# Quadrant scores of two heads, down tiles cut by output half, and the first two gate/up tiles abreast in eight pieces

## The edit

The first two gate/up tiles become two tiles that hold four chunks of the input for two gate and two up blocks each. They arrive in eight pieces, one beside each chunk of x; TensorE takes each piece in three groups of four products as its parts come, into four banks. The token sums come ahead of the last chunk, the norm's factor is spread behind the gate of the third tile, whose sums have banks of their own, and the spreads of positions and lambda move behind the fourth tile. The warm-up has 18 products in place of 14.

Queries are held without zero halves; the scores of two heads are eight products of 64 rows by 64 columns, in the four quadrants of the array, and the second map of odd heads lies in the first 64 rows. The order of maxima, weights and taps on VectorE follows it.

Each down2 tile holds four chunks for one output half: five tiles of the first half, one that holds two chunks of both, five of the second. The first half is copied, folded, added, gained, squared and reduced while tiles of the second come.

```diff
@@ -108,7 +108,7 @@
 HI_BUFS = 3
-WARM_UP = 14
+WARM_UP = 18
 FIRST = 4
...
@@ -116,9 +116,20 @@
+def down2_parts(i):
+    turn = FC // 4
+    if i == turn:
+        return [(b, c) for b in range(2) for c in range(4 * turn, FC)]
+    return [(i // (turn + 1), 4 * (i % (turn + 1)) + k) for k in range(4)]
+DOWN2_TURN = FC // 4
 def tile_plan():
-    plan = [("gu1", c) for c in range(GROUP)]
+    plan = [("first", t) for t in range(2)] + [("gu1", c) for c in range(2, GROUP)]
     for g in range(len(GROUPS)):
...
@@ -271,7 +282,8 @@
         op_a = at("op_a", top[0], [P, DC, OWN])
-        qd_cos, qd_sin = more("qd_cos", [P, HEADS, 2 * OWN]), more("qd_sin", [P, HEADS, 2 * OWN])
+        qd_cos, qd_sin = more("qd_cos", [P, HEADS, OWN]), more("qd_sin", [P, HEADS, OWN])
+        top[0] += 2 * KB
         h_own = more("h_own", [P, DC, OWN])
...
@@ -398,9 +411,17 @@
-        def first_piece(p):
-            return slice(p * TILE // FIRST, (p + 1) * TILE // FIRST)
+        def first_piece(c):
+            return slice(c % FIRST * T, (c % FIRST + 1) * T)
+        def first_landed(c):
+            return w_landed[RAW_SLOT[c // FIRST]] if c % FIRST == FIRST - 1 else w_first[c]
+        def gu_bank(i, j):
+            return (6 if i == 2 else 2 * (i % 2)) + j
...
@@ -451,15 +472,15 @@
             sp.dma_start(par[:, :], columns).then_inc(par_landed, 16)
-            for p in range(FIRST):
-                sp.dma_start(hT[:, 2 * p:2 * p + 2, :], x_view[:, 2 * p:2 * p + 2, :]).then_inc(x_landed[p], 16)
-                cols = first_piece(p)
-                landed = w_first[p] if p < FIRST - 1 else w_landed[0]
-                sp.dma_start(w_raw[0][:, cols], weights[0][:, cols]).then_inc(landed, 16)
-            for n in range(1, N_TILES):
+            for c in range(DC):
+                sp.dma_start(hT[:, c, :], x_view[:, c, :]).then_inc(x_landed[c], 16)
+                cols = first_piece(c)
+                sp.dma_start(w_raw[RAW_SLOT[c // FIRST]][:, cols],
+                             weights[c // FIRST][:, cols]).then_inc(first_landed(c), 16)
+            for n in range(2, N_TILES):
                 load(n)
-                if n == 1:
+                if n == 2:
                     sp.dma_start(const[:, :], constants).then_inc(const_landed, 16)
...
@@ -581,18 +609,18 @@
             def after(kind, i, n):
-                if kind == "gu1":
-                    if i == 0:
-                        column_root(0)
-                        act.wait_ge(r_spread, 1)
-                        act.activation(r_bc[:, :], bank[:, 4, :], ACT.Copy).then_inc(r_copied, 1)
+                if kind == "first" and i == 1:
+                    column_root(0)
+                    act.wait_ge(r_spread, 1)
+                    act.activation(r_bc[:, :], bank[:, 4, :], ACT.Copy).then_inc(r_copied, 1)
+                    gate_up(0)
+                    gate_up(1)
+                elif kind == "gu1":
+                    gate_up(i)
+                    if i == GROUP - 1:
                         act.wait_ge(pos_lam_spread, 2)
-                        act.activation(lam_exp, bank[:, 6, 0:2], ACT.Exp).then_inc(lam_exped, 1)
-                    act.wait_ge(gate_scaled, i + 1)
-                    act.activation(gate[:, i % 2, :], gate[:, i % 2, :], ACT.Silu).then_inc(silu_done, 1)
-                    act.wait_ge(hidden_done, i + 1)
-                    act.activation(h_hi[:, i % H_SLOTS, :], hf[:, i % 2, :], ACT.Copy).then_inc(h_hi_done, 1)
+                        act.activation(lam_exp, bank[:, 4, 0:2], ACT.Exp).then_inc(lam_exped, 1)
                     if i == FC - 4:
...
@@ -723,17 +752,15 @@
             act.wait_ge(par_landed, 16)
-            for p in range(FIRST):
-                act.wait_ge(x_landed[p], 16)
-                for c in (2 * p, 2 * p + 1):
-                    gained_hi(c, G_FFN1)
-                cols = first_piece(p)
-                act.wait_ge(w_first[p] if p < FIRST - 1 else w_landed[0], 16)
-                act.activation(w_hi[0][:, cols], w_raw[0][:, cols], ACT.Copy).then_inc(w_hi_act, 1)
-                for c in (2 * p, 2 * p + 1):
-                    if c in SQUARED:
-                        square(c)
-            hi_part(1)
+            for c in range(DC):
+                act.wait_ge(x_landed[c], 16)
+                gained_hi(c, G_FFN1)
+                cols = first_piece(c)
+                act.wait_ge(first_landed(c), 16)
+                act.activation(w_hi[HI_SLOT[c // FIRST]][:, cols], w_raw[RAW_SLOT[c // FIRST]][:, cols],
+                               ACT.Copy).then_inc(w_hi_act, 1)
+                if c in SQUARED:
+                    square(c)
             for n, tile in enumerate(PLAN):
...
@@ -847,6 +872,23 @@
+            def gate_up(i, n):
+                b = i % 2
+                dve.wait_ge(gate_sum, i + 1)
+                dve.tensor_tensor(gate[:, b, :], bank[:, gu_bank(i, 0), :], r_bc[:, :], ALU.mult).then_inc(gate_scaled, 1)
+                if i == 0:
+                    dve.wait_ge(first_up, 1)
+                else:
+                    dve.wait_ge(w_used, n + 1)
+                dve.tensor_tensor(up[:, b, :], bank[:, gu_bank(i, 1), :], r_bc[:, :], ALU.mult).then_inc(up_scaled, 1)
+                dve.wait_ge(silu_done, i + 1)
+                dve.wait_ge(up_scaled, i + 1)
+                dve.tensor_tensor(hf[:, b, :], gate[:, b, :], up[:, b, :], ALU.mult).then_inc(hidden_done, 1)
+                dve.wait_ge(h_hi_done, i + 1)
+                dve.tensor_tensor(h_lo[:, i % H_SLOTS, :], hf[:, b, :], h_hi[:, i % H_SLOTS, :].bitcast(F32),
+                                  ALU.subtract).then_inc(h_lo_done, 1)
             def keys(h):
...
@@ -864,14 +906,9 @@
                                       each(ang[:, OWN0:T], HEADS), ALU.mult).then_inc(q_parts, 1)
-                dve.wait_ge(consts_set, 4)
                 dve.wait_ge(q_parts, 4)
-                for a in range(2):
-                    part, cols = slice(a * HD, (a + 1) * HD), slice(a * OWN, (a + 1) * OWN)
-                    dve.tensor_tensor(qd_cos[part, :, cols], q_part[part, 0, :, :], q_part[part, 1, :, :],
-                                      ALU.add).then_inc(q_set, 1)
-                    dve.tensor_tensor(qd_sin[part, :, cols], q_part[part, 2, :, :], q_part[part, 3, :, :],
-                                      ALU.subtract).then_inc(q_set, 1)
+                dve.tensor_tensor(qd_cos[:, :, :], q_part[:, 0, :, :], q_part[:, 1, :, :], ALU.add).then_inc(q_set, 1)
+                dve.tensor_tensor(qd_sin[:, :, :], q_part[:, 2, :, :], q_part[:, 3, :, :], ALU.subtract).then_inc(q_set, 1)
...
@@ -882,7 +919,7 @@
                 step(dve.reciprocal(inverse[:, h:h + 1], row_sum[:, h:h + 1]))
-                step(dve.tensor_tensor(weight[:, h:h + 1], inverse[:, h:h + 1], sign, ALU.mult))
+                step(dve.tensor_tensor(weight[:, h:h + 1], inverse[:, h:h + 1], sign[:, h % 2:h % 2 + 1], ALU.mult))
                 dve.tensor_scalar(fold[:, h, :], fold_1, weight[:, h:h + 1], None, ALU.mult).then_inc(fold_set, 1)
...
@@ -995,25 +1032,23 @@
             def after(kind, i, n):
-                if kind == "gu1":
-                    b = i % 2
-                    if i == 0:
-                        token_norm(0)
-                        dve.wait_ge(r_copied, 1)
-                    dve.wait_ge(gate_sum, i + 1)
-                    dve.tensor_tensor(gate[:, b, :], bank[:, 2 * b, :], r_bc[:, :], ALU.mult).then_inc(gate_scaled, 1)
-                    dve.wait_ge(w_used, n + 1)
-                    dve.tensor_tensor(up[:, b, :], bank[:, 2 * b + 1, :], r_bc[:, :], ALU.mult).then_inc(up_scaled, 1)
-                    dve.wait_ge(silu_done, i + 1)
-                    dve.wait_ge(up_scaled, i + 1)
-                    dve.tensor_tensor(hf[:, b, :], gate[:, b, :], up[:, b, :], ALU.mult).then_inc(hidden_done, 1)
-                    dve.wait_ge(h_hi_done, i + 1)
-                    dve.tensor_tensor(h_lo[:, i % H_SLOTS, :], hf[:, b, :], h_hi[:, i % H_SLOTS, :].bitcast(F32),
-                                      ALU.subtract).then_inc(h_lo_done, 1)
-                    if i == 0:
+                if kind == "first" and i == 1:
+                    token_norm(0)
+                    dve.wait_ge(r_copied, 1)
+                    gate_up(0, n)
+                    gate_up(1, n)
+                elif kind == "gu1":
+                    gate_up(i, n)
+                    if i == GROUP - 1:
+                        dve.wait_ge(pos_lam_spread, 1)
+                        dve.tensor_scalar(ang_c[:, :], bank[:, 5, :], inv_freq, None, ALU.mult).then_inc(ang_ready, 1)
                         dve.wait_ge(lam_exped, 1)
-                        dve.scalar_tensor_tensor(out=sign[HD:P, :], in0=lam_exp[HD:P, 1:2], scalar=-LAMBDA_INIT,
-                                                 in1=lam_exp[HD:P, 0:1], op0=ALU.add, op1=ALU.subtract).then_inc(sign_set, 1)
+                        dve.wait_ge(sign_set, 1)
+                        for odd in range(2):
```

(167 more changed lines are left out.)

5 lines of the change are left out of this document (2 added, 3 removed).

## What the kernel has to compute

```python
h = x + 0.5 * swiglu(rms(x), ffn1_w_gu, ffn1_w_down)             # d_ff = 2816
n = rms(h)
a, g, q, k, v = split(n @ w_in)                                  # conv 512+512, q, k 512 each, v 512
u = silu(layer_norm(causal_depthwise_conv(a * sigmoid(g), 31 taps)))
# 4 heads, each with two score maps of 64 wide queries and keys (RoPE), values 128 wide
p1 = softmax(mask(q1 @ k1.T / 8)); p2 = softmax(mask(q2 @ k2.T / 8))
o = rms((p1 - lam * p2) @ v) * (1 - lambda_init)                 # lam from four vectors of 64
h = h + concat(u, o) @ w_out
h = h + softmax((rms(h) @ w_xq) @ (rms(mem) @ w_xk).T / 16) @ (rms(mem) @ w_xv) @ w_xo   # 4 heads, 256 rows
h = h + 0.5 * swiglu(rms(h), ffn2_w_gu, ffn2_w_down)
y = rms(h)
```

## Baseline

| what | us |
|---|---|
| median of the timed runs | 601.56 |
| lowest | 600.21 |
| profiled execution | 603.15 |
| its span, slowest core (the cores: 594.9 to 601.4) | 601.4 |
| TensorE busy | 579.2 (96%) |
| VectorE busy | 275.3 (46%) |
| ScalarE busy | 172.4 (29%) |
| TensorE busy in 10 to 20, 20 to 30, 30 to 40 us | 8.11, 7.93, 10.00 |
| granted clock of TensorE there, and in 40 to 60 us | 0.72, 0.83, 0.83, 1.00 |
| DMA rate in 560 to 570, 570 to 580 us | 330, 338 GB/s |
| fold of the last rows begins, output store is issued | 593.17, 598.36 |

### One profiled run, no edit

The page is one execution under the profiler, slowest core; times in us unless marked ns, Lnnn a source line. Parts: engine busy times, 40 slices in busy tenths (PEclk is TensorE's granted clock), DMA queues, the critical chain, the costliest instruction groups (busy, mean ns, idle before and its releaser), DMA issues.

```text
span 601.4 us, 7781 instructions; the slowest of 8 cores (594.9 to 601.4 us)
## 1 busy us (share of the span) xinstructions
PE 579.2 (96%) x3364; PEld 422.8 (70%) x3364; DVE 275.3 (46%) x350; ACT 172.4 (29%) x234; POOL 105.3 (18%) x64
## 2 busy tenths in 40 slices
PE   6799999999999999999999999999999999999994
PEld 5578888888888888888888887547677357644441
DVE  2837554445353454354344524885961433032213
ACT  4634322122122222222213311762124332122111
POOL 2689996000000000000000000006910000000000
PEclk7889999999999999999999999999999999999998
DMA  8994223132241232321312313497198999999992
GB/s 216 329 318 132 84 74 137 71 100 110 70 141 70 80 131 71 121 89 70 106 35 93 117 71 135 150 296 259 41 306 284 303 335 341 345 343 344 318 349 70
DMA packets 18164, 106.08 MB, mean 176 GB/s; under 512 B 2769, under 2 KB 3921, under 8 KB 6098
## 3 DMA queue, kind: packets, MB, share of 16 engines
q1 hardware_dynamic: 18128, 105.59, 52.1%
q10 hardware_dynamic: 2, 0.00, 0.0%
HBM read 105.32 MB, written 0.26 MB: 176 GB/s over the span
## 4 chain that ended last, share of the span: by engine, by line
PE 83%; DMA 9%; DVE 5%; issue 1%; ACT 1%; SPq 0%; DVEq 0%; ACTq 0%
PE bank L1210 22%; PE bank L1212 22%; PE bank L1211 22%; PE bank L1224 8%; PE bank L1218 7%; DMA w_raw<-in_weights 5%; DMA mem_raw<-in_mem 2%; DVE n_lo L837 2%; DMA hT<-in_xT 2%; DVE ss L1037 1%; DVE w_lo L1182 1%; DVE w_lo L821 0%; PE bank L1255 0%; PE bank L1289 0%; ACT n_hi L482 0%
## 5 line engine op out<-in xcount | busy, mean ns | idle before, releaser
L1210 PE MATMUL bank<-n_hi,w_hi 128*128 128x512 f32 x384 | 153.1, 399 | 7.5 <-DVE w_lo L1182 7.5
L1211 PE MATMUL bank<-n_lo,w_hi 128*128 128x512 f32 x384 | 151.9, 396 | 0.0
L1212 PE MATMUL bank<-n_hi,w_lo 128*128 128x512 f32 x384 | 151.4, 394 | 0.0
L821 DVE TENSOR_TENSOR w_lo<-w_raw,w_hi 128x2048 fp32r<-128x2048 f32 (+1 forms) x37 | 84.2, 2279 | 35.3 <-ACT w_hi L479 35.3
L1210 PEld LDWEIGHTS bank<-n_hi,w_hi 128*128 128x128 f32 x384 | 73.3, 191 | 26.4 <-issue 11.1
L479 ACT ACTIVATE w_hi<-w_raw 128x2048 fp32r<-128x2048 f32 (+1 forms) x37 | 68.7, 1859 | 68.5 <-PE bank L1212 65.3
L1212 PEld LDWEIGHTS bank<-n_hi,w_lo 128*128 128x128 f32 x384 | 73.5, 191 | 15.7
L1211 PEld LDWEIGHTS bank<-n_lo,w_hi 128*128 128x128 f32 x384 | 73.4, 191 | 15.4 <-issue 0.2
L1210 PE MATMUL bank<-h_hi,w_hi 128*128 128x512 f32 x176 | 68.7, 390 | 1.7 <-issue 1.7
L1212 PE MATMUL bank<-h_hi,w_lo 128*128 128x512 f32 x176 | 68.5, 389 | 0.0
L1211 PE MATMUL bank<-h_lo,w_hi 128*128 128x512 f32 x176 | 68.5, 389 | 0.0
(11 more groups left out here) (202 smaller groups left out, 566.7 us busy)
## 6 DMA issues: line engine op xcount, KB each, us to landing
w_raw<-in_weights SPq DMA_DIRECT2D x94, 1024.0 KB, 13.2
hT<-in_xT SPq DMA_DIRECT2D x4, 512.0 KB, 9.9
w_raw<-in_weights SPq DMA_DIRECT2D x4, 256.0 KB, 9.7
memT_raw<-in_memT SPq DMA_DIRECT2D x1, 1024.0 KB, 24.9
w_raw<-in_weights SPq DMA_DIRECT2D x2, 512.0 KB, 3.6
mem_raw<-in_mem SPq DMA_DIRECT2D x1, 1024.0 KB, 12.2
const<-in_constants SPq DMA_DIRECT2D x1, 352.5 KB, 12.7
out_yT<-y SPq DMA_DIRECT2D x1, 256.0 KB, 2.6
```

The lines of the kernel that those rows point to most:

```text
L821: dve.tensor_tensor(w_lo[s][:, 0:w], w_raw[s][:, 0:w], w_hi[HI_SLOT[n]][:, 0:w].bitcast(F32), ALU.subtract).then_inc(w_lo_dve, 1)
L1210: pe.matmul(dst, w[0], x[0], start=first, stop=False)
L1211: pe.matmul(dst, w[0], x[1], start=False, stop=False)
L1212: return pe.matmul(dst, w[1], x[0], start=False, stop=last)
```

## Timing with the edit

Change in run time: -1.5%.

The change makes the kernel 1.5% faster: the ratio of its time to that of the kernel before is 0.9853, with a 95% interval of 0.9828 to 0.9878. On the 601.56 us of before that is 592.7 us; the three of its runs that count took 593.63, 594.14 and 594.16 us. (Some executions of either kernel, with a lower clock on one die, are left out of the ratio.) The profiled execution took 594.16 us, with a span of 592.2 us on its slowest core and 587.2 to 592.2 us over the eight, where the kernel before had 594.9 to 601.4.

What follows compares the result with a forecast made beforehand. Bounds: TensorE waiting for fed pieces below full clock at the start, TensorE's scores, and the weight stream at the end. 601.6 - 5 (start) - 3 (scores) - 1 (end) = 592.6; predicted 593 us, range 587.5 to 599.

Steps and rivals of the forecast that it cites:

- The start, taken at 5 us: First two gate/up tiles: each landed piece feeds 12 products instead of about 6, so waits on VectorE nearly go; 5 us off.
- left part of the low clock in place: At the start: of some 9.6 us lost, the rest beyond 3.3 of waits is mostly clock; only part of it goes.
- that TensorE becomes the limit: At the start: 12 products need 2.7 us at full clock, VectorE two operations per piece; first product near 9 us.
- The scores, taken at 3 us: Scores, about 7 us of TensorE: zero halves go; four quadrants abreast give 3.5 us off, column halves only nothing; 3 taken.
- The wait ahead of the fourth tile: At the start, against the gain: fourth tile waits for the second's scaled gate and up, behind the third gate; about 1 us.
- The end, taken at 1 us: Behind the weight stream: half the folds (0.35), one addition (0.44) and one reduction (0.5 less overlap) leave; 1 us off.
- The reduction counted on: At the end: one reduction leaves the tail because the first output half is done ahead; 0.5 us less overlap.
- That the weight stream only moves earlier: At the end: the stream that sets the time for 32.57 us moves earlier with the work before it.
- The rival: VectorE at 1.5 us for most of 16 operations, quadrants serial, late norm holds fourth tile: about 604 us; no separate chance.

## Looking back

### Why the prediction was right in sum, and where its steps were off

The forecast was 593 us, 1.4% faster, as 5 us at the start, 3 at the scores and 1 at the end. Measured is a ratio of 0.9853. Its terms missed in opposite directions: the start gave more, the scores and the end less. That the sum came out at 593 us is in part luck.

- **The start, taken at 5 us, gave 6.5 us on the median core and 9.2 us between the slowest cores.** This is the main cause of the outcome: the first product of the down tiles, which ends the start, moved from 75.3 to 68.8 us, and with the start alone changed the kernel took 0.9888 of its time (interval 0.9833 to 0.9943) and had that product 7.0 us earlier than a kernel with the old start on the same chip. What was said of the mechanism held: TensorE waited for VectorE's low parts, three operations (two splits of x, one of the weights) for twelve products, and each took up to 1.77 us beside GpSimd's sums of squares and 0.7 alone. Abreast, twelve products need two operations. Two waits of 1.25 and 2.07 us became two of 0.39. With GpSimd's sums cut to a thirty-second in the kernel before, the splits took 0.69 and 0.75 us on average, the waits between the products went and the first down product came 4 us earlier: so the slow splits account for about 4 of the start's 7 us.
- **Between the slowest cores the 9.2 us are made up so:** the first product came 3.5 us earlier; behind it the kernel before ran 11.8 us at a clock of 0.50, with a product every 0.43 us in place of 0.23, which is about 5.5 us lost, and the changed kernel none; and the waits behind the first product fell from 3.3 to 2.4 us in all. (These are 9.9, so 0.7 did not arrive.)
- **The term for the start was too small for two reasons:** the first product came at 7.14 us (7.6 on the median core) and not near 9, and the forecast left part of the low clock in place (0.72, 0.83, 0.83 and then 1.00 in the kernel before), whereas on seven of eight cores it was 1.00 in every 10 us from the start. What of the earlier first product is due to the smaller pieces, to the order of the parts or to the four more warm-up products, no run tells. One step of the forecast was too strong: that TensorE becomes the limit. Beside GpSimd two splits take up to 3.5 us and twelve products 2.7, so there VectorE was the slower, which is the two waits of 0.39; only over all sixteen splits was it the faster.
- **The low clock at the start came with the waits, for the most part, and could not be taken away by a longer warm-up.** With a warm-up of 34 products in place of 14, which carries TensorE to its first product, the kernel took 649.5 us against 649.8: on its slowest core the clock was 1.00 in 10 to 20 us, TensorE stood still for 2.7 of those 10 us, and the clock fell to 0.83 in the next 10. Of TensorE's two speeds, 1.2 and 2.4 GHz, the products at a pitch of 0.43 us ran at the lower, those at 0.23 at the higher. But some falls follow no wait: with the slow splits taken away the clock still fell to 0.50 on two of eight cores, behind twelve small products in a row (two spreads and the token sums), and in the kernel before a stretch at 0.50 begins at 32.7 us behind the same twelve. The change also moved these apart; its share is open.
- **The scores, taken at 3 us, gave 4.1 us of TensorE's time and between 0.1 and 1.9 us net.** Four products in the four quadrants do run abreast: 8.4 us became 4.3. (The forecast had reckoned the scores before at about 7 us, with a pitch of 0.22 us; the profile has 8.4, which is 0.26 for each of 32.) The Trainium skill, page "TensorEngine Tiling (Array Packing)", section "Tiling Modes", gives four independent tiles of 64 by 64; the trace agrees, by that halving. The step that failed was that what TensorE saves there arrives.
- **What took the scores' gain back was a VectorE operation held up by GpSimd.** The change also puts the first head's fold weight (the factor that joins a head's two maps) behind the keys of the last head on VectorE, and there a multiply of one column stood for 5.21 us until GpSimd's tap products (of the convolution) ended; on three cores it and the operation behind it shared that delay. TensorE waited 2.1 to 2.4 us for the fold weight, and on five of the eight cores the clock fell to 0.50 for about 3 us behind the wait and cost about 1.7 more: 4.1 - 2.4 - 1.7 leaves nothing, and on those cores the stretch of keys, scores and values took 62.4 us (one 62.1), where it had taken 62.5; on the three without the fall it took 60.6 to 60.8. With the tap products cut to one of sixteen outputs in the changed kernel the multiply took 0.16 us, the wait was gone and the stretch took 58.4 us on the die with the full clock; the same cut in the kernel before left it at 62.5. So the tap products on GpSimd are what held the gain back, and only behind the change. Whether the fold weight in its old place in VectorE's order would have saved it as well was not run. With the scores alone changed, on a chip that grants 0.81 in many stretches, the stretch took 60.5 to 60.8 us with a wait of 0.4 us at most: TensorE ran 11.6 to 15.1 us of it at 0.81, a product every 0.26 us, and so came 1.5 to 2 us later to the fold. So the wait of 2.1 to 2.4 us itself was seen only in the whole change, on the chip of the times given for it.
- The Trainium skill, page "SBUF — State Buffer", section "SBUF: two separate sides", says that a pair of ports is an exclusive lock between VectorE and GpSimd: of a VectorE operation with two SBUF inputs and a GpSimd operation that reads SBUF, the first to start has it for its whole instruction, and the other blocks. The trace agrees: that one-column multiply ends at 427.00 us, GpSimd's last product at 426.97. But it stood through the rest of one GpSimd product and the whole of the next, and not of one instruction only.
- **The wait ahead of the fourth tile, taken at about 1 us, was 0.56 us.**
- **The end, taken at 1 us, gave 0.5 us.** From the last down2 product's start to the end of the span it takes 8.86 us in place of 9.34 (median core). One addition of 0.44 us went. Half of the folds went too, but not from the path: the addition started 0.73 us behind the fold in both kernels, as in the kernel before the first half's sums were added while the second half was still being folded. The reduction counted on was already covered: both reductions had run one behind the other with only part of the first on the path, and the last one still starts when its squares are done.
- **That the weight stream only moves earlier held.** It sets the time for 32.67 us in place of 32.57, 8.3 us earlier.

The rival (VectorE at the slow rate for most of its sixteen operations, quadrants one after another, the fourth tile held for some us, 604 us) was right in one part: sixteen operations took 1.2 us each on average, and still TensorE was the slower.

### What to carry to other kernels

Where a fed engine waits piece by piece, count the splitting engine's operations for each product and take their durations beside whatever else runs then; more products for each split cured the waits here, and the clock came back with them, while a longer warm-up alone gained nothing. Look also at what stands ahead of a fall of the clock that no wait explains, such as a row of small products. When a stage on the busiest engine is halved, look at once for the next thing that it waits for: a small VectorE operation on its path, placed beside long GpSimd instructions, can cost as much as was won. A sum that comes out right can hide two terms that missed; read the stages before believing the reasons.

### What the runs showed of the hardware

- On five of eight cores a VectorE multiply of 128x1 took 5.2 us beside GpSimd products of 128x992, of which the last two took 2.9 and 2.8 us, so it did not get in between two of them; on the other three it did (2.44 to 2.48 us), and the operation behind it stood for 2.73 to 2.75. The reciprocal just before it took its usual 0.15 us beside the same products.
- The clock fell to 0.50 behind a wait of 2.38 us of TensorE, after it had been busy without a break for the 15 us before (406 to 421 us); on another core the same wait of 2.38 us was followed by the full clock.
- The clock fell to 0.50 without any wait, on two of eight cores, 1 to 1.5 us behind twelve small products (spreads of 1 and 64 rows, and sums with one column) that took 2.7 us.
- On two of the chips used the granted clock was about 0.90 in the mean, at a TensorE that was busy 97 to 98% of the span, and the same kernel took 647 to 650 us in place of 602. It alternated between 1.00 and 0.81 (a product every 0.26 us); with the start alone changed it was 0.81 in all of 20 to 60 us on one core, with no wait of TensorE before.
